# Hymba block with a top-4-of-32 MoE: slot-table arithmetic and the low part of the expert bias moved to other places and engines

## The edit

- `table()` runs on VectorE right behind the second one-hot mask, ahead of `constants(0)`, instead of behind the split of weight chunk 3.
- `bias_low()` is gone from VectorE. GpSimd makes the two subtractions behind its power instruction, ahead of its first gather.
- ScalarE adds 1.0 to the second half of the raw bias in place and then casts it, both behind the exponential; before, one instruction ahead of the exponential did both.
- The split of weight chunk 2 runs behind the two splits of x instead of ahead of them.

```diff
--- before.py
+++ after.py
@@ -441,9 +441,11 @@
             turned(3)
             act.wait_ge(b1_loaded, 64)
             A_(b1_hl[:, 0:D], b1_raw[:, 0:D], ACT.Copy).then_inc(b1_hi_done, 1)
-            A_(b1_hl[:, D:], b1_raw[:, D:], ACT.Identity, bias=1.0).then_inc(b1_hi_done, 1)
             act.wait_ge(top_made, 1)
             A_(gexp[:, :], gexp[:, :], ACT.Exp).then_inc(top_exp, 1)
+            A_(b1_raw[:, D:], b1_raw[:, D:], ACT.Identity, bias=1.0).then_inc(b1_hi_done, 1)
+            act.wait_ge(b1_hi_done, 2)
+            A_(b1_hl[:, D:], b1_raw[:, D:], ACT.Copy).then_inc(b1_hi_done, 1)
             act.wait_ge(gates_t_ps, 1)
             A_(gates_hl[:, :], bank[6][0:3 * E, :], ACT.Copy).then_inc(gates_hi_made, 1)
 
@@ -669,6 +671,16 @@
             G = nc.gpsimd
             pool.wait_ge(h_mean, 1)
             G.tensor_tensor(rms2[:, :], rms2[:, :], power[:, 0:TT], ALU.pow).then_inc(h_rms, 1)
+            pool.wait_ge(h_rms, 1)
+            for i in range(2):
+                pool.wait_ge(b1_hi_done, 2 * i + 1)
+                if i:
+                    pool.wait_ge(b1_lo_done, i)
+                cols = slice(D * i, D * i + D)
+                G.tensor_tensor(b1_hl[E:2 * E, cols], b1_raw[E:2 * E, cols],
+                                b1_hl[E:2 * E, cols].bitcast(F32), ALU.subtract
+                                ).then_inc(b1_lo_done, 1)
+            pool.wait_ge(b1_lo_done, 2)
 
 
 
@@ -936,14 +948,6 @@
                     dst = h[:, t, :].rearrange("p (n c) -> p n c", n=2)
                     V.tensor_tensor(dst, dst, psum[:, b:b + 2, :], ALU.add).then_inc(acc_made, 1)
 
-            def bias_low():
-                dve.wait_ge(b1_hi_done, 2)
-                V.tensor_tensor(b1_hl[E:2 * E, 0:D], b1_raw[E:2 * E, 0:D], f(b1_hl[E:2 * E, 0:D]),
-                                ALU.subtract).then_inc(b1_lo_done, 1)
-                V.scalar_tensor_tensor(b1_hl[E:2 * E, D:], b1_raw[E:2 * E, D:], 1.0,
-                                       f(b1_hl[E:2 * E, D:]), ALU.add, ALU.subtract
-                                       ).then_inc(b1_lo_done, 1)
-
             def a_pass(base, first):
                 for e in range(2 * first):
                     slot_masks(e, base + e)
@@ -956,12 +960,11 @@
                                         f(b2_hl[2 * E:3 * E, :]), ALU.subtract
                                         ).then_inc(b2_lo_done, 1)
                     if e == 1:
+                        table()
                         constants(0)
                     slot_scalars(e, base + e)
                 if first:
                     constants(2)
-                    low_of(dve, EXPERT_SLOT[2], LEAD + 3, (LEAD + 2) % SPLITS)
-                    bias_low()
                 select(0, 0)
                 for j in range(EARLY * first, 4):
                     c = LEAD + j
@@ -970,9 +973,9 @@
                             dve.wait_ge(b1_lo_done, 2)
                         x_part(base, 0, 0)
                         x_part(base, 0, 1, HT)
+                        if first:
+                            low_of(dve, EXPERT_SLOT[2], LEAD + 3, (LEAD + 2) % SPLITS)
                     low_of(dve, EXPERT_SLOT[j], base * PER_EXPERT + (c + 1), c % SPLITS)
-                if first:
-                    table()
                 low(0, base)
                 clamp(base, 0, base * PER_EXPERT + (LEAD + 4))
                 hidden(base, 0)
```

## What the kernel has to compute

```python
def moe_ffn(u, w_router, b_router, w1, b1, w2, b2):     # T = 512 tokens, D = 1024, 32 experts
    logits = xt @ w_router + b_router
    top_val, top_idx = lax.top_k(logits, 4)
    gate = jax.nn.softmax(top_val, axis=-1)
    ...                     # (token, expert) pairs sorted by expert, padded to blocks of 128 rows
    def expert_block(args):
        xb, e = args
        hid = clamped_swiglu(xb @ w1[e] + b1[e])        # w1: 1024 x 2048, b1: 2048 per expert
        return hid @ w2[e] + b2[e]
    ...
    out = segment_sum(ys * row_gate, row_tok)

h = x + W_out . concat[SSD(u), SWA(u)];   h = h + moe_ffn(rmsnorm(h));   y = rmsnorm(h)
```

## The kernel as it stood

| what | before |
|---|---|
| time, median of 3 runs | 1463.87 us (1462.47 to 1465.7) |
| the profiled execution's own time | 1463.12 us |
| its span | 1461.1 us |
| PE busy | 1397.6 us (96%) |
| DVE busy | 1199.6 us (82%) |
| ACT busy | 994.9 us (68%) |
| POOL busy | 187.9 us (13%) |
| mean of one L1056 matmul (first product of expert weights) | 399 ns |
| DMA, mean over the span | 320 GB/s |

### Its profile

One profiled execution on the slowest core, in us unless ns is written; L12 is line 12 of the kernel. 1 busy time (PEld: TensorE's weight loads), 2 busy tenths in 40 slices (PEclk: granted clock), 3 DMA queues, 4 the chain that ended last, 5 costly groups with the idle time before them and its releaser, 6 DMA issues.

```text
span 1461.1 us, 19652 instructions
## 1 busy us (share of the span) xinstructions
PE 1397.6 (96%) x6638; PEld 1149.5 (79%) x6638; DVE 1199.6 (82%) x1025; ACT 994.9 (68%) x935; POOL 187.9 (13%) x116
## 2 busy tenths in 40 slices
PE   6999898698999999999999999999999999999995
PEld 4778786586888888888888888888888888888884
DVE  6476354786999999899889999989999989988996
ACT  5335634266777777777777777777777777777773
POOL 0000120164111111111111111111111111111101
PEclk9999999699999999999999999999999999999998
DMA  8311314598999999999999999999999999999954
GB/s 308 113 58 59 112 55 158 199 381 302 378 390 382 382 385 379 388 384 382 387 381 384 381 386 380 387 380 385 376 386 383 385 379 385 381 377 386 388 187 144
DMA packets 74853, 467.63 MB, mean 320 GB/s; under 512 B 9765, under 2 KB 11854, under 8 KB 24126
## 3 DMA queue, kind: packets, MB, share of 16 engines
q1 hardware_dynamic: 65198, 434.01, 75.8%
q0 software_dynamic: 9616, 33.13, 8.7%
HBM read 443.73 MB, written 23.38 MB: 320 GB/s over the span
## 4 chain that ended last, share of the span: by engine, by line
PE 88%; ACT 3%; DVE 2%; POOL 2%; issue 2%; DMA 1%; SPq 0%; DVEq 0%; POOLq 0%; ACTq 0%
PE psum L1056 23%; PE psum L1057 23%; PE psum L1062 23%; POOL table_dram L713 2%; PE psum L1071 2%; PE psum L1092 2%; PE psum L1828 2%; PE psum L1100 2%; PE psum L1829 2%; PE psum L1830 2%; PE psum L1818 1%; PE psum L1819 1%; PE psum L1820 1%; PE psum L1941 1%; PE psum L1915 1%
## 5 line engine op out<-in xcount | busy, mean ns | idle before, releaser
L613 DVE TENSOR_TENSOR w_lo<-ring,w_hi 128x2048 fp32r<-128x2048 f32 x384 | 876.3, 2289 | 124.7 <-ACT w_hi L604 124.3
L604 ACT ACTIVATE w_hi<-ring 128x2048 fp32r<-128x2048 f32 x384 | 735.6, 1916 | 146.2 <-PE psum L1062 146.1
L1056 PE MATMUL psum<-w_hi,xe_hi 128*128 128x512 f32 x1024 | 408.7, 399 | 10.1 <-ACT w_hi L604 5.4
L1057 PE MATMUL psum<-w_hi,xe_lo 128*128 128x512 f32 x1024 | 402.3, 393 | 0.0
L1062 PE MATMUL psum<-w_lo,xe_hi 128*128 128x512 f32 x1024 | 275.5, 391 | 0.2 <-DVE w_lo L613 0.2
L1056 PEld LDWEIGHTS psum<-w_hi,xe_hi 128*128 128x128 f32 x1024 | 193.4, 189 | 52.2 <-ACT w_hi L604 6.0
L1062 PEld LDWEIGHTS psum<-w_lo,xe_hi 128*128 128x128 f32 x1024 | 192.7, 188 | 42.1 <-DVE w_lo L613 0.6
L1057 PEld LDWEIGHTS psum<-w_hi,xe_lo 128*128 128x128 f32 x1024 | 193.7, 189 | 40.2
L1056 PE MATMUL psum<-w_hi,hid_hi 128*128 128x512 f32 x512 | 205.8, 402 | 1.4 <-DVE hid_lo L897 1.4
L1057 PE MATMUL psum<-w_hi,hid_lo 128*128 128x512 f32 x512 | 200.1, 391 | 0.0
L692 POOL DMA_INDIRECT acc_dram<-y_sb,slot_tab x31 | 57.1, 1842 | 939.8 <-ACT y_sb L778 939.5
(11 more groups left out here) (270 smaller groups left out, 1303.7 us busy)
## 6 DMA issues: line engine op xcount, KB each, us to landing
ring<-stream SPq DMA_DIRECT2D x399, 1024.0 KB, 7.5
acc_dram<-h SPq DMA_DIRECT2D x5, 512.0 KB, 10.1
h<-x SPq DMA_DIRECT2D x1, 2048.0 KB, 7.7
u_dram<-u SPq DMA_DIRECT2D x4, 512.0 KB, 5.6
fin<-acc_dram SPq DMA_DIRECT2D x4, 512.0 KB, 7.2
y<-fin SPq DMA_DIRECT2D x4, 512.0 KB, 2.6
bias_flipped<-band_dram SPq DMA_DIRECT2D x1, 1024.0 KB
b_raw<-b SPq DMA_DIRECT2D x4, 256.0 KB, 7.1
```

The costliest lines, as they stand in the source:

```text
L604: nc.scalar.activation(w_hi[parts][:, :], ring[ringslot][:, :], ACT.Copy).then_inc(hi_done, 1)
L613: nc.vector.tensor_tensor(w_lo[parts][:, :], ring[ringslot][:, :], w_hi[parts][:, :].bitcast(F32), ALU.subtract).then_inc(lo_done, 1)
L1056: MM(outs[n], xh[:, k0 + i, :], wh[:, i, cols], start=(first and i == 0), stop=False)
L1057: MM(outs[n], xl[:, k0 + i, :], wh[:, i, cols], start=False, stop=False)
```

## Timing with the edit

Faster: a run takes 0.77% less time than it did.

| | before | after |
|---|---|---|
| time, median | 1464.78 us (1462.47 to 1466.21) | 1453.78 us (1452.69 to 1455.19) |
| profiled execution, its own time | 1463.12 us | 1455.19 us |
| its span | 1461.1 us | 1453.0 us |

The ratio is 0.9923, with a 95% interval of 0.9905 to 0.9942: 8.5 to 13.9 us faster, 11.0 us by the medians. The two profiled executions lie 7.9 us apart, since that of before is one of its kernel's quick ones and that of after its kernel's slowest; so the traces account for about 8 to 9 us, and shares of the gain are read from them, not its full size.

A forecast was written before the change was run, and what follows sets the result against it. Two chains of waits set the start of the long weight stream, which TensorE then bounds at 96% busy. 5.0 us (first product) and 7.3 us (table) give 12.3 us off 1463.87 us: 1451.6 us, range 1448.5 to 1456.5 us.

The forecast's parts named there:

- the table's wait and stall would vanish: Second chain, the slot table: ScalarE's 9.34 us wait and TensorE's 5.37 us stall vanish, plus 1.9 us restart; 7.3 us together.
- The scatters were to begin near 285 us: GpSimd's table scatters, begun at 301.67 us before, would start near 285 us; the table would land about 16 us earlier.
- slower as feared: Caveat on the table's scatters: the gain would be less if they ran slower beside other transfers; no size given.
- the first product would start 5.0 us earlier: First chain, ending in the first expert's product: 4.7 us off VectorE, less 0.6 us table arithmetic, plus 0.95 us from ScalarE.
- Taking the weight split and the two bias halves out: VectorE between the last `constants` and the split of x: 2.29, 1.22 and 1.21 us leave, 4.7 us in a row.
- Moving ScalarE's second pass over the bias behind the router's exponential: ScalarE's second bias cast, 1.04 us ahead of the exponential VectorE waits for, leaves the router's chain, for 0.95 us.
- GpSimd's subtractions would hold up the first gather: GpSimd's two subtractions: less gain if reaching past 278 us; at some 13 us each, about 1468 us; slower had chance 0.03.
- the two sums: The forecast's two parts: 5.0 us from the first product's earlier start and 7.3 us from the table's vanished wait.

## Looking back

### Why the prediction was right, and which step of it was mis-sized

**The main cause is the table.** In the kernel before, the slot table was computed on VectorE only behind the fourth weight split, GpSimd started its 16 scatters at 301.67 us, and ScalarE, which scales every expert's output by a column of the table, waited 9.34 us for it with the first expert's output ready. TensorE then stalled 5.37 us and restarted at half clock. With the table lines moved behind the second one-hot mask and nothing else changed, the kernel took 1456.59 us against 1465.34 us (ratio 0.9945, interval 0.9928 to 0.9962): about 8.1 us of the 11.0 us gained. Between like matmuls on both sides of the stall it gained 8.09 us, and the fully changed kernel 8.06 us. With everything but that move, it took 1463.83 us (ratio 0.9986, interval 0.9975 to 0.9998). The rest of the gain is the earlier start of the expert products: with the table early in both, the fully changed kernel runs 2.06 us ahead of the one with the table lines alone at like matmuls (1.51 us of it at the first product), and its median lies 2.8 us lower, though the intervals of the two ratios overlap.

**That the table's wait and stall would vanish: right.** The prediction put 7.3 us on it, 5.37 us of stall and an estimated 1.9 us of restart. The two traces give 8.06 us between like matmuls ahead of and behind the stall, so the restart and the catching up were worth 2.7 us. The scatters were to begin near 285 us and began at 287.12 us, 14.55 us earlier than before: GpSimd issues the second gather first, and its slot list came only behind a `constants` instruction of VectorE, at 284.85 us. The table landed 18 us earlier all the same, not 16, because its scatters ran faster, not slower as feared: from the first to the end of the last 34.2 us instead of 40.8 us. Its load back took 5.9 us instead of 3.0 us from issue to landing, which cost part of that.

**That the first product would start 5.0 us earlier: this term was mis-sized.** It started 1.65 us earlier. The parts:

- Taking the weight split and the two bias halves out from between `constants` and the split of x worked: from the first slot scalar to the first product 8.72 us instead of 12.57 us, 3.85 us less, where 4.7 us less 0.6 us for the table's arithmetic was forecast. That arithmetic cost 0.4 us, and the split of x now waited 0.41 us for ScalarE's high part of x.
- Moving ScalarE's second pass over the bias behind the router's exponential was to give 0.95 us. The sum of the exponentials came 0.59 us earlier (268.77 against 269.36 us), because the raw bias landed 0.36 us later in this execution.
- What the prediction left out cost 2.8 us. It feared that GpSimd's subtractions would hold up the first gather. They took 5.39 us and ended at 274.2 us, 7.07 us before the gather was wanted. Instead they held up VectorE on the router's chain: the gate product took 1.97 us instead of 0.17 us and the copy of the gates 1.25 us instead of 0.29 us. With the subtractions cut to 16 columns both fell back to 0.17 and 0.29 us, and the first product came 2.83 us earlier, counted from the sum of the exponentials.

Sum: 3.85 + 0.59 - 2.76 = 1.68 us, which is the 1.65 us measured. The Trainium skill's page "SBUF — State Buffer", section "Who interferes with whom", says that a VectorE instruction with two SBUF inputs, or one in a mode that uses both ports (copies can be), contends with a GpSimd instruction that reads SBUF, that whichever comes first holds the pair for its whole length, and that on Trainium2 `tensor_reduce` never contends. By that rule, the trace agrees: the blocked product has two SBUF inputs and the blocked copy ran beside the second subtraction, while a reduction of 512 columns beside the same subtraction took 1.03 us, as before (1.02 us). The other direction shows too: the first subtraction took 2.35 us, the second, which met a VectorE product of 0.69 us at its start, 2.90 us. That VectorE came first there is inferred from these lengths, as the two starts lie only 0.02 us apart (271.29 and 271.27 us).

**TensorE's clock took some of the early start back in this execution.** The first weight chunk took 5.12 us in the changed kernel and 4.37 us in the one before; both started it at a granted clock of 0.50 (1.2 GHz), and full clock came at about 294 us in both. So 1.65 us of lead was 0.9 us a few chunks later. No run shows that this is a price of the change: with the table lines alone the first product started at 290.31 us, within 0.14 us of the kernel before, and its first chunk took 5.26 us, with full clock only at about 296.5 us. The page "TensorE: Matmul & The Clock Gate" of the Trainium skill, section "What's actually happening", says that the clock rises at points of a free-running time base, so that the moment of the rise varies against the first matmul. The runs agree: the first chunk took 4.37, 5.12, 5.25, 5.26 and 5.26 us in five profiled kernels.

**The total held** because the larger of the two sums was right and the range was 8 us wide. The start gave 3.35 us less than forecast, and only 0.8 us of that came back at the stall, which was luck. The forecast was 12.3 us off 1463.87 us, to 1451.6 us; measured were 11.0 us off 1464.78 us, to 1453.78 us, within the range of 1448.5 to 1456.5 us. The two sums were not independent either: with the bias work moved and the table left late, TensorE's stall grew from 5.37 to 6.84 us and none of the earlier start was left behind it; about 0.5 us of that growth was the earlier start, the rest a table that landed 1.0 us later, counted from the router. That this kernel is by its ratio still 2 us faster than the kernel before (0.3 to 3.7 us) is not explained by its one trace.

### What to carry to other kernels

Follow the chain back from the first wait of an engine that otherwise never waits, here one output scale that hung on a table made by 40 us of scatters: three cheap instructions moved 18 us forward were worth more than 4.7 us of work taken off the engine ahead of the first product. Work handed to an idle GpSimd is not free if VectorE runs a dependent chain at that moment: here a product with two SBUF inputs and a copy lost 2.8 us to it together, while a reduction beside it lost nothing (1.03 us against 1.02 us). So look at what VectorE runs at that moment, and place the work beside reductions. A gain ahead of a later deadline is only a gain when that deadline moves too.

### What the runs showed of the hardware that was not expected

The issue of an indirect scatter on GpSimd lasts 0.98 us while VectorE is idle and mostly two to three times that, once 5.30 us, beside VectorE's weight splits (128x2048, two SBUF inputs). Timeline of GpSimd and VectorE in the changed kernel:

```profile
289.78 2.75 POOL L725 DMA_INDIRECT table_dram<-table_rows,table_at  x1 [0.30 <-issue]
292.84 0.98 POOL L725 DMA_INDIRECT table_dram<-table_rows,table_at  x1 [0.30 <-issue]
294.12 0.98 POOL L725 DMA_INDIRECT table_dram<-table_rows,table_at  x1 [0.30 <-issue]
295.41 0.98 POOL L725 DMA_INDIRECT table_dram<-table_rows,table_at  x1 [0.30 <-issue]
296.70 2.58 POOL L725 DMA_INDIRECT table_dram<-table_rows,table_at  x1 [0.30 <-issue]
```

```profile
289.40 2.28 DVE L615 TENSOR_TENSOR w_lo<-ring,w_hi 128x2048 fp32r<-128x2048 f32 x1
296.13 2.29 DVE L615 TENSOR_TENSOR w_lo<-ring,w_hi 128x2048 fp32r<-128x2048 f32 x1 [4.45 <-ACT w_hi L606]
```

The long scatters overlap the splits and the short ones fall into VectorE's pause from 291.68 to 296.13 us. One that begins just ahead of a split is not stretched: that of 295.41 us here, and in the kernel before one at 330.81 us, 0.98 us long and beside a split for 0.85 us of it. The mean of the 16 falls as more of them meet no split:

| kernel | first scatter | of 16, beside no split | mean of 16 |
|---|---|---|---|
| before | 301.67 us | 1 | 2266 ns |
| changed | 287.12 us | 5 | 1853 ns |
| table lines alone | 284.34 us | 9 | 1487 ns |

That is a second reason why an earlier table lands earlier by more than it was moved. The link to the splits is read from the overlap in the traces; no run took the splits away. Two inputs in SBUF are not all of it: with the table lines alone, a scatter of 0.98 us at 288.06 us ran wholly beside a VectorE instruction with two SBUF inputs on 32 partitions (288.05 us, 1.27 us).
